# A pad of under 512 bytes in front of the second block's buffers

**Profiler page.** One profiled execution on the slowest core, in us unless ns is written; L12 is line 12 of the kernel. 1 busy time (PEld: TensorE's weight loads), 2 busy tenths in 40 slices (PEclk: granted clock), 3 DMA queues, 4 the chain that ended last, 5 costly groups with the idle time before them and its releaser, 6 DMA issues. The chain is left out here.

```text
span 3163.6 us, 41492 instructions
## 1 busy us (share of the span) xinstructions
PE 2996.6 (95%) x13696; PEld 2360.7 (75%) x13696; DVE 2142.8 (68%) x2863; ACT 1615.3 (51%) x2080; POOL 260.5 (8%) x92
## 2 busy tenths in 40 slices
PE   6988988999999999999995999989999999989998
PEld 4655675888888888888883787778888886778887
DVE  6667656999999999999994565344444464344444
ACT  4544435777777777777772323432232324432222
POOL 0000001111122111222112000000000000000000
PEclk9978977999999999999998999999999999999999
DMA  6232237999999999999995221022232321123221
GB/s 215 93 94 80 77 115 249 360 378 373 361 376 375 375 377 375 363 372 377 376 365 209 86 67 57 18 87 93 94 100 87 100 67 50 38 77 97 94 93 67
DMA packets 202748, 609.59 MB, mean 193 GB/s; under 512 B 22280, under 2 KB 35352, under 8 KB 202560
## 3 DMA queue, kind: packets, MB, share of 16 engines
q1 hardware_dynamic: 186064, 551.03, 47.9%
q0 software_dynamic: 9808, 34.76, 2.9%
q10 hardware_dynamic: 6752, 22.15, 1.8%
HBM read 584.80 MB, written 23.07 MB: 192 GB/s over the span
## 5 line engine op out<-in xcount | busy, mean ns | idle before, releaser
L1255 DVE TENSOR_TENSOR weights_low<-pieces,weights_high 128x1024 fp32r<-128x1024 f32 x768 | 908.2, 1216 | 60.1 <-ACT weights_high L1248 56.8
L1248 ACT ACTIVATE weights_high<-pieces 128x1024 fp32r<-128x1024 f32 x768 | 796.4, 1058 | 203.2 <-PE banks L221 197.8
L219 PE MATMUL banks<-weights_high,xT_high 128*128 128x512 f32 x1024 | 409.1, 400 | 0.0
L220 PE MATMUL banks<-weights_low,xT_high 128*128 128x512 f32 x1024 | 405.6, 396 | 0.0
L221 PE MATMUL banks<-weights_high,xT_low 128*128 128x512 f32 x1024 | 405.4, 396 | 0.0
L311 ACT ACTIVATE weights_high<-weights_raw 128x1024 fp32r<-128x1024 f32 x192 | 196.0, 1050 | 297.4 <-PE banks L221 277.7
L321 DVE TENSOR_TENSOR weights_low<-weights_raw,weights_high 128x1024 fp32r<-128x1024 f32 x192 | 231.4, 1221 | 162.4 <-ACT weights_high L311 161.5
L1558 POOL DMA_INDIRECT x_rows<-h_rows,index_now x32 | 219.0, 6842 | 1382.1 <-DVE index_now L1721 1381.8
L219 PE MATMUL banks<-rowsT_high,weights_high 128*128 128x512 f32 x640 | 256.4, 401 | 7.2 <-DVE rowsT_low L2721 4.7
L220 PE MATMUL banks<-rowsT_low,weights_high 128*128 128x512 f32 x640 | 255.4, 399 | 0.0
L221 PE MATMUL banks<-rowsT_high,weights_low 128*128 128x512 f32 x640 | 255.0, 398 | 0.0
(11 more groups left out here) (409 smaller groups left out, 4882.1 us busy)
## 6 DMA issues: line engine op xcount, KB each, us to landing
pieces<-in_w_mlp SPq DMA_DIRECT2D x768, 512.0 KB, 7.7
weights_raw<-in_w_up SPq DMA_DIRECT2D x64, 512.0 KB, 3.7
weights_raw<-in_w_down SPq DMA_DIRECT2D x64, 512.0 KB, 3.2
first_raw<-in_w_ada SPq DMA_DIRECT2D x48, 512.0 KB, 3.8
weights_raw<-in_w_in SPq DMA_DIRECT2D x40, 512.0 KB, 4.2
expert_out<-y ACTq DMA_DIRECT2D x32, 512.0 KB
weights_raw<-in_w_out SPq DMA_DIRECT2D x16, 512.0 KB, 4.5
x<-in_x SPq DMA_DIRECT2D x8, 512.0 KB, 7.3
```

Source lines behind the costliest of these rows:

```text
L219: nc.tensor.matmul(out, a[0], b[0], start=start, stop=False)
L220: nc.tensor.matmul(out, a[0], b[1], start=False, stop=False)
L1248: self.core.nc.scalar.activation(self.hi[:, c % E_PARTS, :], self.raw[:, c % E_RAW, :], ACT.Copy).then_inc(self.high.sem, 1)
L1255: self.core.nc.vector.tensor_tensor(self.lo[:, c % E_PARTS, :], self.raw[:, c % E_RAW, :], self.hi[:, c % E_PARTS, :], ALU.subtract).then_ ...
```

**Starting point.**

| | before |
|---|---|
| median of three runs | 3169.22 us (3169.17 to 3187.89) |
| profiled execution, its time | 3165.98 us |
| profiled execution, its span | 3163.6 us |
| TensorE matmul busy | 2996.6 us (95%) |
| TensorE weight load busy | 2360.7 us (75%), overlaps the matmuls |
| VectorE busy | 2142.8 us (68%) |
| ScalarE busy | 1615.3 us (51%) |

**Computes.**

```python
for layer in range(DEPTH_2):
    h = rms_norm_2(x, attn_norm_w[layer])
    proj = h @ w_in[layer]
    a_q, a_i, a_zf, a_zb, a_g, b_u, c_q, c_k, c_v = jnp.split(proj, SPLIT_POINTS, axis=-1)
    o_a = hgrn2_mixer(a_q, a_i, a_zf, a_zb, a_g, lb_all[layer])
    o_b = fourier_mixer(b_u)
    o_c = dilated_attention_mixer(c_q, c_k, c_v, positions)
    x = x + jnp.concatenate([o_a, o_b, o_c], axis=-1) @ w_out[layer]
    h = rms_norm_2(x, mlp_norm_w[layer])
    x = x + jnp.square(jax.nn.relu(h @ w_up[layer])) @ w_down[layer]
return rms_norm_2(x, final_norm_w)
```

**Change tried.** After the weights' rings are begun, their start address is kept in `hi_at`. Ahead of the zone a tensor is allocated that nothing reads or writes, as long as it takes for the zone's start to have the same remainder modulo 512 bytes (in each partition) as `hi_at`. All buffers of the zone move by that much; nothing else changes.

```diff
         raw = sb("weights_raw", [P, L2_RAW, PIECE])
+        hi_at = nc.sbuf_base
         hi, lo = (sb(n, [P, L2_PARTS, PIECE], F32R) for n in ("weights_high", "weights_low"))
...
         start = nc.sbuf_base
+        sb("second_zone_padding", [P, (hi_at - start) % 512 // 4])
+        start += (hi_at - start) % 512
         sb("second_zone", [P, ZONE // 4])
```

**After the run.** The kernel now needs 0.62% less time.

The kernel with the pad takes 3149.94 us (median of 21 runs, 3144.27 to 3176.4), the kernel before 3170.44 us in the same session (21 runs). The ratio is 0.9938, with a 95% interval of 0.9918 to 0.9958: about 20 us, or 0.6%, faster.

A forecast was written before the change was run, and what follows sets the result against it. TensorE's matmul pace was taken to bound the second block. 1,920 matmuls x 4.4 ns = 8.5 us off if the address is the cause, weighed against an unchanged 3169 us, gave 3162 us, range 3150 to 3174 us.

The forecast's parts named there:

- What bounds the stretch: Second block, 2150 to 2400 us: TensorE busy for all 250.00 us, so only the pace of the matmuls can move the end.
- The cause: Why up matmuls take 233.2 ns and down 228.8: an awkward address of the streamed rows, or the operands' swapped roles.
- an awkward address of the streamed rows: Second block's up products: zone starts 160 to 192 bytes past the weights' remainder, fitting 4.4 ns per matmul; 8.5 us off.
- the swapped roles of the operands: Rival for the 4.4 ns: down streams weights over stationary units, up streams rows; time stays at 3169 us; no chance given.
- The size: Second block's matmuls with streamed rows: 1,920 x 4.4 ns = 8.5 us off TensorE; weighed against no gain, 3162 us.
- the doubt: The possibility that the operands' roles are the cause and the time stays at 3169 us; weighed in to give 3162 us.
- seventeen matmuls of one down group: Down matmuls from 2249.82 to 2253.71 us, 228.8 ns each, set against fifty-nine of up at 233.2 ns each.
- products in which the zone's buffers are stationary: Second block: expected to gain nothing, as their loads run under the matmuls.
- The way to the other side: Second block: operands at one remainder meet in memory; 1,920 + 1,152 + 1,536 products lose some 4.4 ns each, 20 us, 3189 us.

**Why the prediction was right in its direction and too small in its size.**

The prediction gave 3162 us, some 7 below its base of 3169; the gain was 20 us, and the median of 3149.94 us lies 0.06 us below the lower end of the range of 3150 to 3174.

**What bounds the stretch: right.** It said that TensorE alone sets the pace of the second block's dense products and that only the pace of the matmuls can move the end. Span and TensorE's busy time fell together, by 17.5 and 17.6 us, with the other engines' busy time as it was.

**The cause: half right.** It took an awkward address of the streamed rows as the likely cause of their slower pace, with the swapped roles of the operands (which is stationary, which streams) as the other candidate. An address was the cause, but not that of the rows by itself: with weights and zone (the memory of rows and units) both moved to the remainder of 448 modulo 512, at which the zone had been slow, matmuls started every 226.7 ns and the kernel took 3144.8 us; with the zone at a multiple of 128 bytes but 128 past the weights, every 233.3 ns and 3172.3 us. The main cause of the gain is that, before, the weights' parts and the zone's buffers began at different remainders modulo 256 (0 and 192), which made a matmul up to 6.7 ns longer, and that they now begin at equal ones: the median at the clock of 0.96 fell from 3165.5 or 3166.4 us to 3145.9. Moving the low parts of the weights alone, with the zone where the change put it, took the kernel back to 3158.3 us. So the right direction owes something to luck: the pad mended the zone's place against the weights, while the reason given was the place of the rows by itself.

**The size: the step that failed.** The sum was 1,920 matmuls with streamed rows at 4.4 ns, 8.5 us, cut to 7 for the doubt. Two terms of it were mis-sized. The quick pace was read from seventeen matmuls of one down group (weights streamed over stationary units) at 228.8 ns and taken as what a matmul can do; but down was slowed by the same cause, in some groups to 229.1 ns and in others to 233.3, and the pace with equal remainders is 226.7 ns. The streamed rows thus gave 6.5 ns each, 12.5 us, instead of 4.4 ns and 8.5 us. And it said that products in which the zone's buffers are stationary would gain nothing, as their loads run under the matmuls; they gave 4.8 us (units) and 1.7 us (rows). Weight loads indeed run under the matmuls: one takes 188 ns and begins some 3 ns after a matmul starts, and the next matmul starts 226.7 ns after that one at the best mean pace. Their busy time did not change (2360.7 and 2360.3 us). But that they are hidden does not make the place of a stationary operand free.

**The way to the other side: it did not come.** The prediction named, as the strongest way to a slower kernel, that two operands at one remainder would meet in the same part of the memory, for 3189 us. One remainder is the fast case in every layout that was run.

The sums of the other layouts bear the cause out as well. In each trace the mean distances from start to start are taken for the 1,920 matmuls that stream rows, the 1,536 down products and the 1,152 that stream weights over stationary rows. Times their numbers they ask for a time above that of the changed kernel, and it stands beside the distance of the medians at the clock of 0.96, which come from three sessions (the kernel before differs by 0.9 us between two of them):

| layout | asked for by the starts, us | measured, us |
|---|---|---|
| weights and zone both at 448 | 0 | -1.1 |
| zone 128 bytes past the weights | 27.6 | 26.4 |
| zone 256 bytes away from the weights | 0.1 | 0.3 |
| low weights alone moved, by 192 | 13.2 | 12.4 |
| all low parts 128 past the high ones | 19.1 | 20.0 |
| the same, the three matmuls in another order | 26.1 | 25.2 |
| the kernel before | 19.1 | 19.6 and 20.5 |

Are other engines' accesses to the memory the cause? In 43 us near the end of the layout with the zone 128 past the weights (3117 to 3160), where the DMA engines are busy for a share of only 0.10, 119 distances from start to start that overlapped an instruction of another engine average 233.4 ns, and 65 that overlapped none 233.2 ns. The loss is there when no other engine works beside TensorE.

The Trainium skill, "TensorE: Matmul & The Clock Gate", section "Step-by-step: what each phase is for", says that TensorE has two independent read ports to SBUF and that "Loading the next tile's weights doesn't steal SBUF read bandwidth from the running matmul." Read as a rule on placement, that would leave the time at 3166. The traces do not bear out this reading: the pace is 226.7 or 233.3 ns at the same granted clock, with nothing but the addresses changed, and the measurement decides. Whether the load is what the stream meets, the runs do not show.

**What to carry to other kernels.**

Where TensorE streams fp32r products of this shape (128 x 128 by 128 x 512) back to back, lay out all operands, high and low parts, stationary and moving, so that their starts have the same remainder modulo 256 bytes within a partition; a few small tensors allocated in between are enough to spoil it, and a pad mends it. Read the pace from starts over whole groups, and compare several groups before one is taken as undisturbed: means of modelled durations (401 to 394 ns here) and a piece of one quick group (228.8) both hid where the floor was. A hidden weight load is not a reason to leave its operand out of the sum.

**What the runs showed of the hardware that was not expected.**

Two mean paces come back over whole groups. At the upper level of the clock, 2.4 GHz (granted 1.00), 226.67 ns are 544 cycles and 233.33 ns are 560. The paces in between (229.1, 231.0) are means over matmuls of unequal distances, and so is the slow one: with the zone 128 bytes past the weights, nearly all single distances in down are 229 to 230 or 237 to 238 ns, and the mean is 233.3. In the first layer of the second block of the kernel before, down groups alternated between 229.1 and 233.3 ns with the same remainders and order, while in the second layer all took 229.0; what picks the one or the other is open.

With unequal remainders, the order of the three matmuls of a product costs time by itself: with the low parts 128 bytes past the high ones and all addresses the same, the median went from 3165.9 to 3171.1 us. With equal remainders another order was not run.

The first block of the same kernel fits the rule. By the allocations its first projection has both operands at remainder 32, and its matmuls start 227.0 ns apart. The experts stream weights at 32 over stationary rows and activations at 160, 128 bytes apart; the timeline of TensorE before, in a run of 45 such matmuls at a granted clock of 1.00:

```profile
999.70 0.39 PE L219 MATMUL banks<-weights_high,actT_high 128*128 128x512 f32 x1
...
1009.92 0.40 PE L221 MATMUL banks<-weights_high,actT_low 128*128 128x512 f32 x1
```

10.22 us for 44 steps are 232.3 ns. Whether a pad there would shorten the kernel wasn't tried. The experts have 4,608 such matmuls, and 5.6 ns each would be 26 us if TensorE alone set the pace; that is an estimate. TensorE is busy for all of the 800 us from 700 to 1500 us, but VectorE is busy for 767.51 us and the DMA engines for a share of 0.97, so other limits stand close behind.
